# Some of a decoder layer's expert dot products are multiplied on GpSimd and summed on ScalarE

## The chip, the cores and the metric

The kernel runs on all 8 cores of one Trainium2 chip. Each core computes 64 of the 512 tokens of one layer, and no core talks to another. The time is that of the slowest core, in microseconds (us) on the device. A core has TensorE (matmuls, PE in the profile), VectorE (DVE), ScalarE (ACT), GpSimd (POOL), a queue for plain transfers (SyncE, SP) and 16 DMA engines that bring data from HBM. GpSimd also issues the gathers here: transfers whose source rows are picked by a list of indices.

## The reference

One layer: attention and a short convolution side by side, then an expert mixer (PEER). The part that matters here is the mixer:

```python
q = jnp.einsum('bld,df->blf', x, w_query).reshape(B, L, PEER_HEADS, 2, D_KEY // 2)
s1 = jnp.einsum('blhd,nd->blhn', q[..., 0, :], keys1)
s2 = jnp.einsum('blhd,nd->blhn', q[..., 1, :], keys2)
v1, i1 = lax.top_k(s1, PEER_TOPK)          # 16 of 128, for each of 8 heads
v2, i2 = lax.top_k(s2, PEER_TOPK)
...                                        # 16 best pairs: expert = i1 * 128 + i2
gate = jax.nn.softmax(best, axis=-1)
...
ue, ve = u[eb], v[eb]                      # rows of 1024 floats out of 16384
act = jax.nn.gelu(jnp.einsum('bthkd,btd->bthk', ue, xb))
return jnp.einsum('bthk,bthkd->btd', gb * act, ve)
```

The result is added to the stream and normed once more. Each token reads 8 x 16 = 128 experts, each with one row of `u` and one of `v`, all in float32.

## The kernel before

The first third of the span holds the norm, the projections, attention, the convolution and the output projection. Their weights come through SP's queue. Then the mixer starts. The 128 partitions hold 64 tokens twice, once for each head of a pair, so there are four pairs of heads with 16 experts each: 64 "rows". Row n is one gather on GpSimd's queue. It brings, for each partition, the 8 KB of one expert (`u` and `v` side by side), 1 MB in all, into slot n % 14 of `ring`. Later rows have half and quarter gathers at the end. From row 32 on a gather skips experts that another half has already (`fetched`).

The life of a row: GpSimd issues its gather once the slot is free (`v_added` of row n - 14, counted by TensorE). When it has landed, VectorE multiplies the `u` half with the tokens, which lie in PSUM (`Q[0]`), and sums: one instruction with a sum (`dot_rows`, L1426). After four rows (a group) ScalarE applies gelu (`gelu_of`), VectorE multiplies with the gates (`weigh`), ScalarE spreads each weight over a diagonal (`diag_of`, `w_diag`), and TensorE adds diagonal times `v` half to the result in PSUM (`add_rows`).

Rows 32 to 55 are paired: where a token of the other half needs the same expert, its share is computed from the row that is there. Who shares with whom is found by a matching (`mark_keys` to `match_mates`, `turn_mates`, `route_gates`, `match_gates`). In a paired row VectorE does a second dot (L1432) with the mate's token, fetched by TensorE (`fetch_mates`), and adds its weight to the diagonal (L1450). `fetch_mates` multiplies with `token_parts`, the tokens split into a rounded part and, in the lower half, its remainder (`part_tokens`: two passes of VectorE, L1471 and L1472).

The order on each engine is that of the code: each engine's block is a list written by hand, and semaphores are the only other tie. `route_gates` issues 24 matmuls, whose outputs fill four PSUM banks, between `turn_mates` and the rows of group 6 (24 to 27).

## Time and profile before

| | |
|---|---|
| median of 3 runs | 282.32 us (282.15 to 282.32) |
| the profiled execution | 281.14 us |
| its span, slowest core (core 6) | 279.3 us |
| spans of all cores | 276.5 to 279.3 us |
| VectorE busy | 217.9 us, 78% |
| TensorE busy | 215.2 us, 77% |
| ScalarE busy | 86.6 us, 31% |
| GpSimd busy | 73.1 us, 26% |
| moved by DMA | 88.52 MB, mean 317 GB/s |
| of that the gathers' queue (q0) | 63.71 MB, 67.0% of the DMA engines' time |

The span runs from the first to the last instruction of a core, and the execution's time has 1.84 us more around it. A busy share is an average over stages. DMA shares are of all 16 engines. An engine's idle time is put down to whoever released it last.

### The profile page before, as it was taken

How to read it: one execution, taken by the hardware profiler on the slowest of the kernel's cores; microseconds unless marked ns; L12 is line 12 of the kernel's file. 1: busy time of each engine (PE TensorE's matmuls, PEld its weight loads, DVE VectorE, ACT ScalarE, POOL GpSimd, SP SyncE). 2: the span in 40 equal slices, each digit the busy share in tenths (PEclk: the TensorE clock that was granted, in tenths of full speed). 3: DMA queues.
4: the chain of work that ended last, by engine and by line, in shares of the span. 5: the costliest groups of instructions: out<-in, count | busy, mean ns of one | idle time of the engine just before them, and what ended most of it. 6: DMA issues, size and time to landing. Idle time of an engine off the chain costs nothing.

```text
span 279.3 us, 3952 instructions; the slowest of 8 cores (276.5 to 279.3 us)
## 1 busy us (share of the span) xinstructions
PE 215.2 (77%) x1254; PEld 111.0 (40%) x1254; DVE 217.9 (78%) x710; ACT 86.6 (31%) x239; POOL 73.1 (26%) x82
## 2 busy tenths in 40 slices
PE   7899999999994673774387918999477966965793
PEld 3676445556863540222255303963112312211220
DVE  3556674454599989799989999977999999999471
ACT  3337335521222352139683013210012012012124
POOL 1110000000167405273002526116314424425000
PEclk9999999999999599596558968659859779779779
DMA  5999999999989999999999999999999999999940
GB/s 137 302 327 305 349 322 332 337 347 345 332 291 299 344 340 334 347 341 348 336 343 347 338 340 309 334 339 321 348 347 334 351 340 337 352 340 325 302 173 38
DMA packets 16535, 88.52 MB, mean 317 GB/s; under 512 B 2621, under 2 KB 3901, under 8 KB 7413
## 3 DMA queue, kind: packets, MB, share of 16 engines
q0 software_dynamic: 9520, 63.71, 67.0%
q1 hardware_dynamic: 6996, 24.57, 26.7%
q8 instruction: 10, 0.16, 0.2%
q14 instruction: 9, 0.07, 0.1%
HBM read 91.41 MB, written 0.26 MB: 328 GB/s over the span
## 4 chain that ended last, share of the span: by engine, by line
PE 31%; DVE 25%; DMA 21%; issue 11%; ACT 7%; POOL 2%; SPq 2%; DVEq 0%; POOLq 0%; ACTq 0%
PE Q L464 28%; DMA ring<-experts,expert 10%; DMA ring<-experts,fetched 8%; DVE products L1432 4%; DVE ring L1426 3%; DMA x<-x_cols 3%; DVE y_rows L1510 3%; POOL ring L1114 2%; ACT marks L887 2%; DVE y_rows L1426 2%; DVE oh L1488 1%; DVE topi L1342 1%; ACT w_diag L887 1%; ACT L887 1%; SPq L411 1%
## 5 line engine op out<-in xcount | busy, mean ns | idle before, releaser
L464 PE MATMUL Q<-ring,w_diag 128*64 128x512 f32 x256 | 76.7, 733 | 30.5 <-ACT w_diag L887 24.1
L1114 POOL DMA_INDIRECT ring<-experts,expert x32 | 33.7, 1053 | 108.6 <-DVE expert L1367 57.5
L464 PEld LDWEIGHTS Q<-ring,w_diag 128*64 128x64 f32 x256 | 19.3, 162 | 72.6 <-issue 36.9
L1114 POOL DMA_INDIRECT ring<-experts,fetched x30 | 31.3, 1042 | 54.1 <-PE Q L464 47.3
L1426 DVE CUSTOM_DVE_ANT_0 ring<-ring,Q 128x1024 f32<-128x1024 f32 x32 | 37.3, 1217 | 2.0 <-DMA ring<-experts,expert 2.0
L1426 DVE CUSTOM_DVE_ANT_0 y_rows<-ring,Q 128x1024 f32<-128x1024 f32 x28 | 34.1, 1217 | 1.8 <-DMA ring<-experts,fetched 1.6
L887 ACT ACTIVATE acts<-dots,ss 128x4 f32<-128x4 f32 (+2 forms) x18 | 5.3, 297 | 87.4 <-DVE dots L1426 87.4
L1432 DVE CUSTOM_DVE_ANT_0 products<-ring,Q 128x1024 f32<-128x1024 f32 x24 | 29.2, 1217 | 2.2 <-PE Q L464 2.1
L464 PE MATMUL Q<-token_parts,mate_rows 128*128 128x512 f32 x48 | 20.4, 520 | 3.6 <-DVE mate_dots L1432 3.6
L887 ACT ACTIVATE w_diag<-small_t,weight 128x64 f32<-128x64 f32 x62 | 16.6, 337 | 17.7 <-DVE weight L1443 12.7
L464 PEld LDWEIGHTS Q<-token_parts,mate_rows 128*128 128x128 f32 x48 | 8.8, 225 | 24.8 <-issue 14.8
L464 PE MATMUL Q<-wq,hT 128*64 128x128 f32 x256 | 16.5, 288 | 0.0
L464 PEld LDWEIGHTS Q<-wq,hT 128*64 128x64 f32 x256 | 15.1, 146 | 1.7 <-issue 1.6
L464 PE MATMUL Q<-w_conv,x 128*32 128x512 f32 (+1 forms) x96 | 15.6, 600 | 0.0
L464 PE MATMUL Q<-w_first_t,x 128*128 128x160 f32 (+2 forms) x96 | 14.4, 325 | 0.9 <-DVE x L1169 0.7
L887 ACT ACT_TABLE_LOAD x10 | 12.8, 1283 | 0.9 <-PEq L1682 0.7
L464 PEld LDWEIGHTS Q<-w_first_t,x 128*128 128x128 f32 (+1 forms) x96 | 10.9, 171 | 5.0 <-issue 2.9
L464 PE MATMUL Q<-marks,oh 128*128 128x256 bf16 x32 | 7.6, 418 | 4.3 <-ACT marks L887 4.3
L1169 DVE TENSOR_SCALAR x<-x,small_t 128x528 f32<-128x528 f32 x8 | 4.0, 495 | 8.3 <-ACT sq L887 8.3
L464 PE MATMUL Q<-gate_halves,mate_rows 128*128 128x64 f32 x48 | 9.7, 399 | 0.7 <-ACT mate_rows L887 0.7
L464 PEld LDWEIGHTS Q<-gate_halves,mate_rows 128*128 128x128 f32 x48 | 9.5, 309 | 0.9 <-ACT mate_rows L887 0.9
L1510 DVE SCALAR_TENSOR_TENSOR y_rows<-small_t,key,Q 128x128 f32<-128x128 f32 x32 | 8.7, 347 | 0.0
(266 smaller groups left out, 310.7 us busy)
## 6 DMA issues: line engine op xcount, KB each, us to landing
wq<-w_query SPq DMA_DIRECT2D x8, 1024.0 KB, 21.1
w_conv<-w_conv SPq DMA_DIRECT2D x12, 512.0 KB, 14.2
x<-x_cols SPq DMA_DIRECT2D x8, 264.0 KB, 7.3
w_out_conv<-w_out SPq DMA_DIRECT2D x2, 1024.0 KB, 21.8
w_out_att<-w_out SPq DMA_DIRECT2D x2, 1024.0 KB, 24.6
w_first_t<-w_first SPq DMA_DIRECT2D x8, 208.0 KB, 7.5
w_uq_t<-w_uq SPq DMA_DIRECT2D x1, 768.0 KB, 10.8
ring<-experts,expert POOLq DMA_INDIRECT x32, 23.3
```

The costliest lines, as they stand in the source:

```text
L411: sp.dma_start(w_first[:, k, :], wfirst_d[k]).then_inc(wfirst_loaded[k], 16)
L464: return nc.tensor.matmul(out, lhsT, rhs, start=start, stop=stop)
L887: return nc.scalar.activation(to, src, f, **kw)
L1114: nc.gpsimd.indirect_dma_start(ring[:, n % SLOTS, :], None, experts_d, bass.IndirectOffsetOnAxis(ap=index, axis=0), bounds_check=NK * NK - ...
L1169: V.tensor_scalar(x[:, k, 0:L], x[:, k, 0:L], vec(V_G1, k), None, ALU.mult).then_inc(x_ready, 1)
L1342: return V.max_index(idx, vals, values)
L1426: V.tensor_tensor_reduce(out=to, in0=row, in1=Q[0][:, :], scale=1.0, scalar=0.0, op0=ALU.mult, op1=ALU.add, accum_out=dots[:, p, j:j + 1]) ...
L1432: V.tensor_tensor_reduce(out=products[1], in0=row, in1=Q[2 + s % 2][:, :], scale=1.0, scalar=0.0, op0=ALU.mult, op1=ALU.add, accum_out=mat ...
L1488: V.tensor_tensor(oh2[:, gs, :], iota_bf[:, :].unsqueeze(1).broadcast_to(shape), key2_bf[:, gs].unsqueeze(2).broadcast_to(shape), ALU.is_e ...
L1510: V.scalar_tensor_tensor(picked[:, g % PART, :], iota[:, 0:NK], key2[:, g:g + 1], cell_banks[i % 4][:, NK * j:NK * (j + 1)], ALU.is_equal, ...
```

## The change

There are three parts.

1. Twelve rows are "multiplied apart": 20, 21, 24, 25, 28, 29 and every fourth from 32 to 52. GpSimd multiplies their `u` half with a copy of the tokens in SBUF (`token_rows`, since GpSimd works from SBUF), right after the issue of the gather eight rows later. For rows under 32 the product goes back into the ring, for the others into one of two buffers (`apart`). ScalarE then sums each product with a copy that accumulates, ahead of the group's gelu. VectorE skips these dots. ScalarE makes `token_rows`, and it also makes the first, rounded `token_parts`, which VectorE did. The first dots now wait for ScalarE's copy (`rows_kept`) and not for the matmul.
2. `route_gates` is cut: 6 matmuls (one bank) ahead of group 6 and 18 behind it. VectorE's `match_gates` waits bank by bank, and takes 6, not 4, ahead of weighing group 7.
3. Some semaphores in the front are merged (`pads_set` into `constants_set`, two into `latents_squared`).

```diff
+ROUTED = 6
+APART = 1
+def multiplied_apart(n):
+    return 20 <= n < ROWS - PART and n % FOUR < (2 if n < FIRST_MATCHED else APART)
...
+        def product_of(n):
+            return ring[:, n % SLOTS, 0:D] if n < FIRST_MATCHED else apart[:, (apart_before(n) - len(INPLACE)) % 2, :]
...
-            def route_gates():
+            def route_gates(a, b):
                 pe.wait_ge(match_copied, mates_copied(MAINS // FOUR))
-                for s in range(MAINS):
+                for s in range(a, b):
                     last = mm(routed_gates(s), mate_rows[:, s, :].bitcast(f32), gate_halves[:, :, :].rearrange("p h n -> p (h n)"), True, True)
-                last.then_inc(match_summed, 1)
+                    if s % ROUTED == ROUTED - 1 or s == MAINS - 1:
+                        last.then_inc(match_summed, 1)
...
             turn_mates()
-            route_gates()
+            route_gates(0, ROUTED)
             add_rows(*GROUPS[BEFORE - 2])
+            route_gates(ROUTED, MAINS)
...
             def gelu_of(n):
                 p, part = group_at(n)
-                sc.wait_ge(u_dotted, GROUPS[n][1])
+                for i in range(*GROUPS[n]):
+                    if multiplied_apart(i):
+                        sc.wait_ge(multiplied, apart_before(i) + 1)
+                        act(product_of(i), product_of(i), ACT.Copy, accum_out=dots[:, p, i % TOPK:i % TOPK + 1]).then_inc(row_summed, 1)
+                if apart_before(GROUPS[n][1]):
+                    sc.wait_ge(row_summed, apart_before(GROUPS[n][1]))
+                sc.wait_ge(u_dotted, dotted_before(GROUPS[n][1]))
...
             act(final_gain[:, :], bank(3, 0), ACT.Copy).then_inc(rows_kept, 1)
+            sc.wait_ge(x2_done, 1)
+            act(token_rows[:, :], Q[0][:, :], ACT.Copy).then_inc(rows_kept, 1)
             gate_of(0)
             gate_of(1)
             take_query(2)
             gelu_of(0)
             diag_of(0)
+            act(token_parts[:, :], token_rows[:, :], ACT.Copy, scale=ss2[:, 2:3]).then_inc(rows_kept, 1)
             take_query(3)
...
+            def multiply(n):
+                pool.wait_ge(row_loaded[n % SLOTS], landed(n))
+                if n == APARTS[0]:
+                    pool.wait_ge(rows_kept, 2)
+                if apart_before(n) >= len(INPLACE) + 2:
+                    pool.wait_ge(row_summed, apart_before(n) - 1)
+                nc.gpsimd.tensor_tensor(product_of(n), ring[:, n % SLOTS, 0:D], token_rows[:, :], ALU.mult).then_inc(multiplied, 1)
...
+                if n >= PART and multiplied_apart(n - PART):
+                    multiply(n - PART)
...
-                    dve.wait_ge(row_loaded[i % SLOTS], landed(i))
-                    V.tensor_tensor_reduce(out=to, in0=row, in1=Q[0][:, :], scale=1.0, scalar=0.0,
-                                           op0=ALU.mult, op1=ALU.add, accum_out=dots[:, p, j:j + 1]).then_inc(u_dotted, 1)
+                    if not multiplied_apart(i):
+                        dve.wait_ge(row_loaded[i % SLOTS], landed(i))
+                        V.tensor_tensor_reduce(out=to, in0=row, in1=Q[0][:, :], scale=1.0, scalar=0.0,
+                                               op0=ALU.mult, op1=ALU.add, accum_out=dots[:, p, j:j + 1]).then_inc(u_dotted, 1)
+                    elif paired:
+                        dve.wait_ge(row_loaded[i % SLOTS], landed(i))
...
-                chain(V.tensor_scalar(token_parts[:, :], Q[0][:, :], ss2[:, 2:3], None, ALU.mult))
+                dve.wait_ge(rows_kept, 3)
```

What this does to the order of instructions shows best in two places. The first is GpSimd's list, which before ends with gathers only. Rows 25 to 31 are the `x7`, row 32 is the first `fetched`:

```order
L1114 DMA ring<-experts,expert 128x2048 [waits v_added,chosen]
L1114 DMA ring<-experts,expert 128x2048 [waits v_added] x7
L1114 DMA ring<-experts,fetched 128x2048 [waits v_added,match_taken]
L1114 DMA ring<-experts,fetched 128x2048 [waits v_added] x29
L1123 DMA ring<-experts,half_row 128x1024 [waits v_added] x2
```

After the change, from the product of row 20 (`rows_kept`) on, with one row of gathers ahead of it:

```order
L1166 DMA ring<-experts,expert 128x2048 [waits v_added] x4
L1153 TENSOR_TENSOR ring<-ring,token_rows 128x1024 [waits rows_kept,row_loaded6]
L1166 DMA ring<-experts,expert 128x2048 [waits v_added]
L1153 TENSOR_TENSOR ring<-ring,token_rows 128x1024 [waits row_loaded7]
L1166 DMA ring<-experts,expert 128x2048 [waits v_added] x2
L1166 DMA ring<-experts,fetched 128x2048 [waits v_added,match_taken]
L1153 TENSOR_TENSOR ring<-ring,token_rows 128x1024 [waits row_loaded10]
L1166 DMA ring<-experts,fetched 128x2048 [waits v_added]
L1153 TENSOR_TENSOR ring<-ring,token_rows 128x1024 [waits row_loaded11]
L1166 DMA ring<-experts,fetched 128x2048 [waits v_added] x3
L1153 TENSOR_TENSOR ring<-ring,token_rows 128x1024 [waits row_loaded0]
L1166 DMA ring<-experts,fetched 128x2048 [waits v_added]
```

Each product stands behind the gather eight rows later, and ahead of all further gathers: the products of rows 20 and 21 follow gathers 28 and 29, and those of rows 28 and 29 follow gathers 36 and 37.

The second place is TensorE's list around the routing of the gates. `ring,w_diag` are the result's matmuls (two for each row), `gate_halves,mate_rows` is the routing, `token_parts,mate_rows` fetches mates. Before:

```order
L464 MATMUL Q<-ring,w_diag 64x512 x16
L464 MATMUL Q<-ident_bf,mate_at 128x128 x24
L464 MATMUL Q<-gate_halves,mate_rows 128x64 x24
L464 MATMUL Q<-ring,w_diag 64x512 x12
L464 MATMUL Q<-token_parts,mate_rows 128x512 x4
L464 MATMUL Q<-ring,w_diag 64x512 x2
L464 MATMUL Q<-token_parts,mate_rows 128x512 x2
```

After:

```order
L496 MATMUL Q<-ring,w_diag 64x512 x16
L496 MATMUL Q<-ident_bf,mate_at 128x128 x24
L496 MATMUL Q<-gate_halves,mate_rows 128x64 x6
L496 MATMUL Q<-ring,w_diag 64x512 x8
L496 MATMUL Q<-gate_halves,mate_rows 128x64 x18
L496 MATMUL Q<-ring,w_diag 64x512 x4
L496 MATMUL Q<-token_parts,mate_rows 128x512 x4
L496 MATMUL Q<-ring,w_diag 64x512 x2
```

Eighteen of the 24 routing matmuls have moved behind the eight matmuls of rows 24 to 27.

## Rows read from the trace of the kernel before

**Rows 1.** The page: its head, and the DMA line of its 40 slices.
```profile
span 279.3 us, 3952 instructions; the slowest of 8 cores (276.5 to 279.3 us)
...
DMA  5999999999989999999999999999999999999940
```

**Rows 2.** Stretches: busy us (x instructions) by engine, PEclk, DMA share, GB/s.
```profile
90.00:240.00 150.00, 104.96 (x497) 50.26 (x498) 137.79 (x443) 45.33 (x135) 51.31 (x49) 0.75 0.99 339
240.00:264.00 24.00, 17.18 (x54) 4.96 (x50) 20.46 (x46) 3.43 (x13) 7.94 (x8) 0.84 0.99 330
```

**Rows 3.** The chain of waits, 244 to 280 us: start, us, what.
```profile
244.83 23.28 DMA ring<-experts,fetched
...
268.24 1.22 DVE products L1426
```

**Rows 4.** Waits after 200 us, core 6: total us, times, longest.
```profile
DVE products L1426 <- DMA ring<-experts,fetched: 3.3, 2, 1.8
```

**Rows 5.** The same view of core 3.
```profile
DVE products L1426 <- DMA ring<-experts,fetched: 0.6, 1, 0.6
```

**Rows 6.** GpSimd's gathers issued at 126.55 and 127.89 us, tile ring.
```profile
DMA to landing us min/median/max: 32.1/33.1/34.0
```

**Rows 7.** Timeline of GpSimd: start, us, instruction, idle before and releaser.
```profile
127.89 1.05 POOL L1114 DMA_INDIRECT ring<-experts,expert  x1 [0.30 <-issue]
150.78 0.99 POOL L1114 DMA_INDIRECT ring<-experts,expert  x1 [21.84 <-PE Q L464]
...
155.31 0.99 POOL L1114 DMA_INDIRECT ring<-experts,expert  x1 [2.25 <-PE Q L464]
...
172.42 1.96 POOL L1114 DMA_INDIRECT ring<-experts,fetched  x1 [0.31 <-issue]
...
174.68 0.99 POOL L1114 DMA_INDIRECT ring<-experts,fetched  x1 [0.30 <-issue]
...
187.69 0.99 POOL L1114 DMA_INDIRECT ring<-experts,fetched  x1 [12.02 <-PE Q L464]
```

**Rows 8.** Groups by line and form, several engines: total us, mean ns, idle before.
```profile
L1426 DVE CUSTOM_DVE_ANT_0 ring<-ring,Q 128x1024 f32<-128x1024 f32 x32 | 37.3, 1217 | 2.0 <-DMA ring<-experts,expert 2.0
...
L464 PE MATMUL Q<-gate_halves,mate_rows 128*128 128x64 f32 x48 | 9.7, 399 | 0.7 <-ACT mate_rows L887 0.7
...
L887 ACT ACTIVATE marks<-oh,own_id 128x1024 bf16<-128x1024 bf16 x4 | 4.6, 1143 | 1.5 <-DVE oh L1488 1.5
...
L1102 POOL COPY own_x<-x 128x64 f32<-128x64 f32 x8 | 2.5, 312 | 14.3 <-DMA x<-x_cols 14.3
...
L1471 DVE TENSOR_SCALAR token_parts<-Q,ss 128x1024 fp32r<-128x1024 f32 x1 | 1.3, 1279 | 0.0
...
L1097 POOL IOTA distance<- 128x128 int32 x1 | 0.2, 225 | 0.0
...
L1100 POOL IOTA own_ids<- 128x32 int32 x1 | 0.1, 144 | 0.0
```

**Rows 9.** The gather issued at 155.31 us, tile ring.
```profile
DMA to landing us min/median/max: 15.5/15.5/15.5
```

**Rows 10.** The gather issued at 174.68 us, tile ring.
```profile
DMA to landing us min/median/max: 24.9/24.9/24.9
```

**Rows 11.** Timeline of VectorE, 169.9 to 174 us.
```profile
170.02 3.50 DVE L1543 TENSOR_TENSOR mate_at<-tokens_bf,mate_token 128x1024 bf16<-128x1024 bf16 x3
```

**Rows 12.** Stretches of ten us and their mean from 160 to 260, columns as before.
```profile
160.00:260.00 100.00, 74.46 (x258) 30.16 (x260) 92.14 (x234) 16.75 (x57) 36.69 (x36) 0.77 0.99 337
130.00:140.00 10.00, 4.53 (x25) 2.64 (x23) 9.52 (x35) 7.41 (x23) 0.00 (x0) 0.50 1.00 343
150.00:160.00 10.00, 8.53 (x60) 3.34 (x56) 9.90 (x71) 1.36 (x5) 5.47 (x6) 1.00 0.98 344
190.00:200.00 10.00, 7.99 (x32) 2.63 (x28) 7.91 (x15) 0.00 (x0) 6.32 (x7) 1.00 0.99 330
200.00:210.00 10.00, 6.50 (x13) 1.94 (x14) 9.59 (x23) 1.56 (x6) 0.98 (x1) 0.50 0.99 348
```

More of the change, by code:

```diff
@@ L98, in group_at, with apart_before, dotted_before @@
     return first // TOPK, slice(first % TOPK, (last - 1) % TOPK + 1)
+def multiplied_apart(n):
+    return 20 <= n < ROWS - PART and n % FOUR < (2 if n < FIRST_MATCHED else APART)
+APARTS = [n for n in range(ROWS) if multiplied_apart(n)]
+INPLACE = [n for n in APARTS if n < FIRST_MATCHED]
+def apart_before(n):
+    return sum(i < n for i in APARTS)
+def dotted_before(n):
+    return n - apart_before(n)
 def landed(n):
@@ L469, in _ @@
                 mm(bank(3, 1), junk[:, 0:128], junk[:, 0:512], True, True)
-            pe.wait_ge(pads_set, 1)
+            pe.wait_ge(constants_set, 3)
             for k in range(KD):
```

51 lines of the change are left out of this document (29 added, 22 removed).

## The prediction

> **What bounds the kernel now.** I read four views in this order: the page's head and slices, stretches of the span, the end of the chain of waits, and the gathers from issue to landing.
>
> The slowest core spans 279.3 us and the fastest 276.5, so all cores tell one story. The page's DMA line reads 9 in nearly every slice [rows 1]. Over 90 to 240 us the stretches show VectorE busy for 137.79 of 150 us, and the DMA engines at a share of 0.99 and 339 GB/s; up to 264 us the share is still 0.99 [rows 2]. Two resources are full, and the question is which one holds the other up.
>
> The end answers it. The last long piece of the chain is the landing of the gather issued at 244.83 us: it takes 23.28 us, and VectorE starts that row's dot at 268.24 [rows 3], having waited 3.3 us for this landing and one before it [rows 4]. This is row 61, the last whole row. What follows (the dots of rows 61 to 63, gelu, scalings, matmuls, the final norm) takes 279.3 - 268.2 = 11.1 us. On core 3 VectorE idles least, and even there it waited 0.6 us for a landing [rows 5]. So time = landing of row 61 + 11.1 us.
>
> When does row 61 land? At 339 GB/s a row of 1 MB takes about 3.1 us. Gathers take 15.5, 24.9 and 34.0 us from issue to landing [rows 6, 9, 10], so most of that is queueing behind five to eleven rows, and a gather issued earlier only queues longer. What could move row 61 is a hole in the queue. The thinnest place I found is behind GpSimd's longest pause: row 25 is issued at 127.89 and lands 34.0 us later, at 161.9; row 26 is issued at 150.78 [rows 6, 7]. Even there the DMA engines held 11.1 us of work. There is no hole to fill.
>
> **The change part by part.** Products on GpSimd: rows 20, 21, 24, 25, 28, 29 and 32, 36, 40, 44, 48, 52, so 12.
> Removed from VectorE: 12 dots of 1.22 us, 14.6 us, and one of the two passes of part_tokens, 1.28 us [rows 8]: 15.9 us, all before row 56.
> Added to ScalarE: 12 sums over 1024 elements and two copies of the tokens. Its one form of 128x1024 costs 1143 ns [rows 8], so about 14 x 1.14 = 16 us, and reading out the sums on top. ScalarE is busy for 45.33 of 150 us in the main stretch [rows 2] and has room. The first copy stands ahead of the first dots, the second ahead of take_query(3): they can hold up early rows by 1.14 us each, under a cover of 11.1 us or more. If that cover were gone they would cost 2.3 us.
> Added to GpSimd: 12 products of 128x1024. No row shows one. From below: VectorE's product with sum, 1.22 us. From above: GpSimd's copy of 128x64 takes 312 ns; sixteen times that is 5.0 us, and twice for two inputs 10.0. Between: its iotas of 128x128 and 128x32 take 225 and 144 ns [rows 8], so 0.84 ns an element for one stream; three streams of 1024 elements are 2.6 us. I take 2.6, because a slope leaves out the fixed part of which the 312 ns mostly consist, and keep 1.2 and 10.0.
>
> The GPSIMD Engine Reference of the Trainium skill, section 3.1, has 4497 ns for a two-input tensor_tensor of 2048 fp32 elements. Half of that, 2.25 us, is an estimate by that page; no run here has shown it yet. The sum by it would be the same.
>
> Behind a product the next gathers queue, and each product also waits for its own row, eight behind the gather just issued. While it waits, eight gathers are outstanding: some 8 x 2.86 = 23 us of work, as rows 37 to 61 land 2.86 us apart (row 37 at 174.68 + 24.9 = 199.6, row 61 at 268.2 [rows 3, 7, 10]). So its wait can't empty the queue; its duration could. One gather costs GpSimd 1.0 us and 0.3 of issue, 1.3 [rows 7]. From row 28 on, at 155.31, it would run like this if nothing else held it:
> row 29 at 155.31 + 1.3 + 2.6 = 159.2, while row 28 lands at 155.31 + 15.5 = 170.8 [rows 7, 9]: cover 11.6 us;
> row 38, ten gathers and six products later, at 155.31 + 13.0 + 15.6 = 183.9, or when its slot is free; row 37 lands at 199.6: cover 15.7 us, against 11.9 now, as it is issued at 187.69 [rows 7, 10].
> In the paired rows GpSimd has 4 x 1.3 + 2.6 = 7.8 us of work for four rows that land in 11.4. The queue keeps its cover, and the cost is 0.
>
> Routing of the gates. The 24 matmuls take 9.7 us [rows 8] and stand ahead of those of rows 24 to 27, for which row 38's gather waits (12.02 us [rows 7]). With 6 ahead and 18 behind, row 24's slot can be free 18/24 x 9.7 = 7.3 us sooner. TensorE's work stays the same. Gain on the path: 0, since row 38's gather has its cover already.
>
> Merged semaphores in the front (constants_set, latents_squared): the same waits, 0.
>
> The sum: row 61's landing 268.2 + 0, the tail 11.1 + 0, the span 279.3. The profiled execution took 281.14 us around that span; the median of the runs is 282.32, which is 1.18 more. On the median I forecast 282.3, no change. What changes is inside: VectorE reaches each landing earlier and waits longer for it.
>
> A row speaks against the saving itself. Beside the three mate_at instructions, which read two SBUF operands on VectorE from 170.02 for 3.50 us, a gather's issue on GpSimd took 1.96 us, not 0.99 [rows 7, 11]. The two engines can hold each other up. If each of six paired groups lost one product, 2.6 us, ahead of its w_diag additions on VectorE, 15.6 us would be given back, as much as was saved. That adds to the chance of no change.
> The SBUF — State Buffer page of the Trainium skill, "Who interferes with whom", says that a VectorE instruction with two SBUF inputs contends with a GpSimd instruction that reads SBUF, and the later one blocks for the whole of the other. By that rule the w_diag additions meet the products; the dots, whose second input is in PSUM, don't.
>
> **The rivals.**
> Faster, the DMA rate isn't fixed: from 160 to 260 us its mean is 337 GB/s, and its best ten us have 348 [rows 12]. If earlier issues held it at 348, the 104 us from 160 to 264 would shrink by 104 x (1 - 337/348) = 3.3 us: 279.0. For it: the rate varies at a share of 0.99. Against it: 130 to 140 us, with gathers that land 34 us after issue, has 343, no better than the 344 at 150 to 160, with 15.5 [rows 6, 9, 12]. Depth of the queue buys nothing there.
> Slower, contention: gathers move more slowly while GpSimd works. Place: rows 28 to 60. For it: 130 to 140 us, with GpSimd idle, has 343 GB/s, and 190 to 200, with GpSimd busy for 6.32 us, has 330 [rows 12]: 13/343 in ten us, 0.38 us lost, so 0.06 us for each us of its work. Products add 12 x 2.6 = 31 us: 1.9 us, 284.2. Against it: 150 to 160, with 5.47 us busy, has 344. It decides from the first product on, if products load the memory as issues may.
> Slower, long products: GpSimd becomes the source of the landings. Row 38 would be issued at 168.3 + 6 M for products of M us, and the queue is dry at 199.6, so the point is M = 5.2 us. Beyond it each us costs 6: M = 5.5 gives 1.7 us, 284.0, and 10.0 would give 28.7.
> It doesn't do what it says: a dot over two engines is ready later than VectorE's, so weights come no sooner. Row 29's product ends at 183.9; sum and gelu behind it end at about 185.4. VectorE, two dots and a pass ahead of today by then, waits for that in weigh(7), and some us of the saving are lost. Price: 282.3 again, as all of it is under cover.
>
> **How the numbers follow.** Forecast, with the case just named: 0.50. Higher rate: 0.28, with gains from 0.6 to 3.3 us. Contention: 0.15. Long products: 0.07. A measurement of this kernel can tell about 0.2%, 0.56 us, from no change. Faster by more than that 0.28, within it 0.50, slower 0.22. The likeliest case's own range is 281.7 to 282.9. The range reaches down to half of the rate's gain, 280.6, and up to most of the contention's price, 283.9.
>
> **What would show it.** Right: a DMA share of 0.99 at 339 GB/s from 90 to 240 us; row 61 landing at 268 +- 1 us; VectorE waiting at the end for landings 8 us or more, not 3.3; products of 2.2 to 3 us; row 38 issued before 187. Wrong in the cover: two us between 155 and 240 with a DMA share under 0.9, or gathers that land within 5 us of issue. Contention: a share of 0.99 under 336 GB/s. Wrong altogether, and faster: row 61 landing before 267 at a rate above 342 GB/s, or a tail behind it shorter than 11.1 us.

## The result, and the profile after

The change makes the kernel slower. In the comparison right behind the prediction the changed kernel takes 286.53 us (median of 4, 285.90 to 287.38) and the kernel before 282.24 (median of 4): ratio 1.0164, 95% interval 1.0145 to 1.0184. That is 2.6 us beyond the upper end of my range. Two repeats, each on another chip, gave 1.0170 (1.0134 to 1.0206) and 1.0158 (1.0118 to 1.0198). Ratios and intervals here leave disturbed runs out, so a ratio can differ a little from that of the two medians beside it.

The page of the changed kernel, its head, the busy times and the DMA line of the 40 slices:

```profile
span 284.7 us, 3985 instructions; the slowest of 8 cores (278.9 to 284.7 us)
PE 221.8 (78%) x1254; PEld 112.2 (39%) x1254; DVE 216.7 (76%) x685; ACT 101.3 (36%) x265; POOL 102.0 (36%) x94
DMA  6999999999989999999999999999999999999901
```

Cores 3 and 5 are its slowest, both at 284.7 us; the page is that of core 3. Two stretches of it (us, busy us and instructions by engine, PEclk, DMA share, GB/s), to be held against [rows 2]:

```profile
90.00:240.00 150.00, 106.08 (x480) 48.53 (x482) 130.17 (x405) 55.53 (x150) 71.52 (x56) 0.68 0.99 339
240.00:264.00 24.00, 18.48 (x52) 5.62 (x50) 20.28 (x41) 5.21 (x16) 12.81 (x11) 0.70 1.00 328
```

The DMA engines look as before: a share of 0.99 and 339 GB/s up to 240 us. Whoever reads only this line sees no change at all. VectorE has 130.17 us of work in that stretch. For the same core of the kernel before the view gives:

```profile
90.00:240.00 150.00, 104.71 (x536) 50.30 (x535) 135.85 (x445) 46.47 (x135) 49.60 (x48) 0.78 0.99 340
```

The rows differ in one thing more: TensorE's mean granted clock (PEclk) is 0.68 on core 3 now and was 0.78 before, a mean over times at 0.50 and at 1.00 as [rows 12] show them. That matters for the waits below.

The end tells the cases apart. First VectorE of the kernel before, core 3 (start, us, instruction, idle before and releaser): the dots of rows 60, 61 and 62.

```profile
265.92 1.21 DVE L1426 CUSTOM_DVE_ANT_0 y_rows<-ring,Q 128x1024 f32<-128x1024 f32 x1
267.77 1.22 DVE L1426 CUSTOM_DVE_ANT_0 products<-ring,Q 128x1024 f32<-128x1024 f32 x1 [0.63 <-DMA ring<-experts,fetched]
...
269.48 1.22 DVE L1426 CUSTOM_DVE_ANT_0 y_rows<-ring,Q 128x1024 f32<-128x1024 f32 x1
```

Then the changed kernel, core 3, the same three rows, and the gather of row 61 with its landing:

```profile
272.54 1.22 DVE L1480 CUSTOM_DVE_ANT_0 y_rows<-ring,Q 128x1024 f32<-128x1024 f32 x1
273.68 1.22 DVE L1480 CUSTOM_DVE_ANT_0 products<-ring,Q 128x1024 f32<-128x1024 f32 x1
...
275.45 1.22 DVE L1480 CUSTOM_DVE_ANT_0 y_rows<-ring,Q 128x1024 f32<-128x1024 f32 x1
...
257.30 1.03 POOL L1166 DMA_INDIRECT ring<-experts,fetched  x1 [0.16 <-issue]
...
DMA to landing us min/median/max: 9.9/9.9/9.9
```

Row 61 lands at 257.30 + 9.9 = 267.2 us, where I had it, at 268 ± 1. But its dot starts at 273.68, without any wait: the row lies there for 6.5 us. Before, the dot started at 267.77 and had waited 0.63 us for the landing. What follows it is as long as ever: 284.7 - 273.7 = 11.0 us now, 278.7 - 267.8 = 10.9 us on this core before, 11.1 us in [rows 3]. So the 5.9 us by which the dot is late are the 6.0 us of the span on this core. On this core the bound has moved from the gathers to the engines that work on the rows.

Why is VectorE late, with twelve dots less to do? Its groups by form, changed kernel, core 3 (total us, mean ns | idle before and what ended it):

```profile
L1499 DVE TENSOR_TENSOR weight<-acts,gate_kept 128x4 f32<-128x4 f32 x7 | 4.8, 691 | 0.4 <-ACT acts L921 0.4
L1495 DVE SCALAR_TENSOR_TENSOR weight<-acts,gate_inv,gate 128x4 f32<-128x4 f32 x8 | 4.5, 562 | 2.5 <-ACT acts L921 2.4
L1573 DVE TENSOR_TENSOR is_main<-other,own_id 128x24 f32<-128x24 f32 x1 | 3.1, 3074 | 0.0
L1602 DVE SCALAR_TENSOR_TENSOR gate_kept<-skip,gate_all 128x32 f32<-128x32 f32 x1 | 2.3, 2341 | 0.0
L1586 DVE SCALAR_TENSOR_TENSOR is_main<-other,is_main 128x24 f32<-128x24 f32 x1 | 2.1, 2093 | 0.0
```

In the kernel before, core 3, the two groups of weights are:

```profile
L1439 DVE SCALAR_TENSOR_TENSOR weight<-acts,gate_inv,gate 128x4 f32<-128x4 f32 x8 | 1.8, 222 | 2.3 <-ACT acts L887 2.3
L1443 DVE TENSOR_TENSOR weight<-acts,gate_kept 128x4 f32<-128x4 f32 x7 | 1.1, 158 | 0.4 <-ACT acts L887 0.4
```

The two `is_main` and `gate_kept` took 0.18 to 0.19 us each there. So eighteen small instructions take 16.8 us instead of some 3.4. The waits for ScalarE's gelu in these rows (2.4 and 0.4 us now, 2.3 and 0.4 before) have not grown: that the dots of a group are now finished by ScalarE is not what makes VectorE late. The timeline of VectorE beside GpSimd's says what does. GpSimd of the changed kernel, core 3:

```profile
159.84 1.03 POOL L1166 DMA_INDIRECT ring<-experts,expert  x1 [0.16 <-issue]
160.90 2.35 POOL L1153 TENSOR_TENSOR ring<-ring,token_rows 128x1024 f32<-128x1024 f32 x1
...
170.56 2.35 POOL L1153 TENSOR_TENSOR ring<-ring,token_rows 128x1024 f32<-128x1024 f32 x1
...
177.70 2.45 POOL L1153 TENSOR_TENSOR ring<-ring,token_rows 128x1024 f32<-128x1024 f32 x1
...
230.80 2.35 POOL L1153 TENSOR_TENSOR apart<-ring,token_rows 128x1024 f32<-128x1024 f32 x1
```

And VectorE there, the same kernel and core:

```profile
160.23 3.07 DVE L1573 TENSOR_TENSOR is_main<-other,own_id 128x24 f32<-128x24 f32 x1
...
170.87 2.09 DVE L1586 SCALAR_TENSOR_TENSOR is_main<-other,is_main 128x24 f32<-128x24 f32 x1
...
177.86 2.34 DVE L1602 SCALAR_TENSOR_TENSOR gate_kept<-skip,gate_all 128x32 f32<-128x32 f32 x1
...
230.95 1.22 DVE L1488 CUSTOM_DVE_ANT_0 products<-ring,Q 128x1024 f32<-128x1024 f32 x1 [1.85 <-PE Q L496]
...
232.10 1.09 DVE L1499 TENSOR_TENSOR weight<-acts,gate_kept 128x4 f32<-128x4 f32 x1
```

Add start and length in each pair. The instructions of VectorE end at 163.30, 172.96, 180.20 and 233.19 us, the products at 163.25, 172.91, 180.15 and 233.15: each ends 0.04 or 0.05 us after the product that it met. Three of them started 0.16 to 1.30 us after their product. The first began 0.67 us ahead of it, while GpSimd was still issuing the gather in front of the product. All eight cores of this trace have such an instruction (`is_main` on cores 2 and 3, `other` on the rest), begun 0.54 to 0.68 us ahead of the product and 2.95 to 3.08 us long. In the kernel before, core 3, `is_main` also began within a gather's issue, with no product behind it, and took its usual time (GpSimd's row first, then VectorE's):

```profile
163.65 0.99 POOL L1114 DMA_INDIRECT ring<-experts,expert  x1 [1.51 <-PE Q L464]
164.25 0.18 DVE L1517 TENSOR_TENSOR is_main<-other,own_id 128x24 f32<-128x24 f32 x1
```

So the product holds it, and can do so shortly before its own record begins. The dot at 230.95, whose second operand is in PSUM, runs beside the same product and takes its usual 1.22 us.

The second new cost stands in brackets in the row of 230.95: VectorE waited 1.85 us for TensorE. The waits of the changed kernel, core 3, from 150 to 275 us (waiting instruction <- what it waited for: total us, times, longest) have two such lines:

```profile
DVE products L1488 <- PE Q L496: 7.9, 5, 1.9
DVE y_rows L1610 <- PE Q L496: 5.8, 3, 5.2
```

Before, the same core had:

```profile
DVE products L1432 <- PE Q L464: 1.6, 1, 1.6
DVE y_rows L1553 <- PE Q L464: 1.6, 1, 1.6
```

The first line is VectorE's wait for a mate: the dot that was taken away used to run while TensorE fetched it. The second is its wait for the routed gates, of which 18 now stand behind the matmuls of group 6.

Not all of the growth is the change's. Both are waits for TensorE, and the cores of one execution differ in TensorE's mean granted clock. All cores of the changed kernel's profiled execution (the waits in us):

| core | span, us | granted clock | wait for mates | wait for routed gates |
|---|---|---|---|---|
| 0 | 278.9 | 0.859 | 3.5 | 3.3 |
| 1 | 278.9 | 0.865 | 4.0 | 4.0 |
| 2 | 282.6 | 0.802 | 7.2 | 4.6 |
| 3 | 284.7 | 0.794 | 7.9 | 5.8 |
| 4 | 281.4 | 0.848 | 3.6 | 3.5 |
| 5 | 284.7 | 0.856 | 4.2 | 4.3 |
| 6 | 281.5 | 0.848 | 4.3 | 4.3 |
| 7 | 283.9 | 0.856 | 4.2 | 4.3 |

Core 3 before had 0.853. Against it core 5, at 0.856 and just as late as core 3, waits 8.5 us instead of 3.2: 5.3 us more, where core 3 at 0.794 waits 10.5 us more. Cores 4 to 7 have something else that cores 0 to 3 have not: from 90 to 150 us VectorE stops for 4.8 to 6.5 us in all while it chooses the experts, and the profile names no other engine that it waits for. In the trace of the kernel before, cores 0 to 3 have these stops (4.6 to 6.6 us), so the change doesn't make them, and there they cost nothing: that kernel has room for them. In this trace of the changed kernel the two cores with neither a lower clock nor stops, 0 and 1, end at 278.9 us, no later than the kernel before. The room is what the change has taken away, and the cores that need it are the late ones.

### The profile page after: what moved, and what is told of

Same layout as the page of the kernel before. It is cut to its first block and busy times, and to the rows that moved or that the text cites. A ratio compares the mean times of both kernels' runs of the same rounds, so it can differ in the third digit from the quotient of the medians.

```text
span 284.7 us, 3985 instructions; the slowest of 8 cores (278.9 to 284.7 us)
## 1 busy us (share of the span) xinstructions
PE 221.8 (78%) x1254; PEld 112.2 (39%) x1254; DVE 216.7 (76%) x685; ACT 101.3 (36%) x265; POOL 102.0 (36%) x94
## 5 line engine op out<-in xcount | busy, mean ns | idle before, releaser
L496 PE MATMUL Q<-ring,w_diag 128*64 128x512 f32 x256 | 83.6, 793 | 31.3 <-ACT w_diag L921 25.7
L496 PEld LDWEIGHTS Q<-ring,w_diag 128*64 128x64 f32 x256 | 20.8, 171 | 74.4 <-issue 37.5
L1480 DVE CUSTOM_DVE_ANT_0 ring<-ring,Q 128x1024 f32<-128x1024 f32 x26 | 30.4, 1215 | 2.3 <-DMA ring<-experts,expert 2.3
L1480 DVE CUSTOM_DVE_ANT_0 y_rows<-ring,Q 128x1024 f32<-128x1024 f32 x22 | 26.7, 1216 | 0.3 <-issue 0.2
L496 PE MATMUL Q<-token_parts,mate_rows 128*128 128x512 f32 x48 | 21.2, 550 | 3.0 <-DVE mate_dots L1488 2.9
L496 PEld LDWEIGHTS Q<-token_parts,mate_rows 128*128 128x128 f32 x48 | 9.9, 246 | 26.4 <-issue 14.9
L496 PE MATMUL Q<-w_conv,x 128*32 128x512 f32 (+1 forms) x96 | 15.6, 600 | 0.0
L1153 POOL TENSOR_TENSOR ring<-ring,token_rows 128x1024 f32<-128x1024 f32 x6 | 14.2, 2373 | 0.2
L1153 POOL TENSOR_TENSOR apart<-ring,token_rows 128x1024 f32<-128x1024 f32 x6 | 14.2, 2360 | 0.2
L496 PEld LDWEIGHTS Q<-w_first_t,x 128*128 128x128 f32 (+1 forms) x96 | 11.1, 171 | 5.3 <-issue 3.4
L1610 DVE SCALAR_TENSOR_TENSOR y_rows<-small_t,mate_column,Q 128x64 f32<-128x64 f32 x24 | 5.1, 274 | 5.8 <-PE Q L496 5.8
```

Source lines behind the costliest of these rows:

```text
L496: return nc.tensor.matmul(out, lhsT, rhs, start=start, stop=stop)
L1153: nc.gpsimd.tensor_tensor(product_of(n), ring[:, n % SLOTS, 0:D], token_rows[:, :], ALU.mult).then_inc(multiplied, 1)
L1480: V.tensor_tensor_reduce(out=to, in0=row, in1=Q[0][:, :], scale=1.0, scalar=0.0, op0=ALU.mult, op1=ALU.add, accum_out=dots[:, p, j:j + 1]) ...
L1610: V.scalar_tensor_tensor(picked[:, s % PART, 0:2 * MATCHED], iota[:, 0:2 * MATCHED], mate_column[:, s:s + 1], routed_gates(s), ALU.is_equa ...
```

## The experiments

These theories went in. **A, the port:** a product on GpSimd holds up every instruction of VectorE that reads two operands in SBUF, and this gives back what the removed dots had saved. **B, the cover:** what was lost is the work that hid TensorE's fetches and routings. A third reason, **C**, was the delay of the gathers behind each product on GpSimd. Line numbers of the experiments are their own, shifted by a few from those of the changed kernel.

**Products left out.** The diff, on the changed kernel:

```
-                if n >= PART and multiplied_apart(n - PART):
-                    multiply(n - PART)
...
-                        sc.wait_ge(multiplied, apart_before(i) + 1)
-                        act(product_of(i), product_of(i), ACT.Copy, accum_out=...)
+                        sc.wait_ge(row_loaded[i % SLOTS], landed(i))
+                        act(summed_at(i), ring[:, i % SLOTS, 0:D], ACT.Copy, accum_out=...)
```

ScalarE then sums the landed row itself, so twelve of the dots are left out of the result.

> The changed kernel without GpSimd's 12 products: ScalarE sums the landed row itself (the rows 32 and later: an idle buffer), so the twelve first dots are not the reference's. All waits, the queue of gathers and TensorE's order stay. Theory A (products share a port with VectorE's operations on two SBUF operands, which took 0.7 to 3.1 us instead of 0.2 beside them, 13 us in all): without products these go back to 0.2 us, VectorE has its 16 us of room, the gathers bound again, 281.5 to 283. Theory B (what is lost is the cover: VectorE stands for TensorE's fetched mate in each paired group, 1.9 us six times, and for the routing, 5 us): 284.5 to 286.5, with VectorE's waits for TensorE as long as now. Theory C (the products hold up the gathers behind them on GpSimd): 281.5 to 283 as in A; the next run tells C from A.

It took 287.2 us on a chip where the kernel before took 287.02: ratio 0.9999 (0.9972 to 1.0026). As that chip is slower for the kernel before, too, I ran it once more.

> The run without products once more, for a chip on which the kernel before takes 282 us (in the first group it took 287.02, and this 0.9999 of it). The twelve first dots are not the reference's. Theory A (the products' lengthening of VectorE, 13 us, is what brings the loss; the lost covers alone fit into the room that twelve dots less leave): 0.997 to 1.003 of before, while the changed kernel was 1.017 of it. Rival (lost covers): 1.005 to 1.015.

282.8 us against 282.63, ratio 1.001 (0.9975 to 1.0045). The page and the groups of this run, core 3:

```profile
PE 212.8 (76%) x1254; PEld 107.0 (38%) x1254; DVE 204.2 (73%) x685; ACT 101.0 (36%) x265; POOL 73.4 (26%) x82
...
L1497 DVE SCALAR_TENSOR_TENSOR weight<-acts,gate_inv,gate 128x4 f32<-128x4 f32 x8 | 1.8, 222 | 6.0 <-ACT acts L925 6.0
L1501 DVE TENSOR_TENSOR weight<-acts,gate_kept 128x4 f32<-128x4 f32 x7 | 1.1, 159 | 0.4 <-ACT acts L925 0.4
```

VectorE's busy time is 204.2 us instead of 216.7. The products cost VectorE 12.5 us, nearly all that the twelve dots had given (the eighteen records above are longer by 13.4 us; records can overlap), and without them the whole loss is gone. VectorE waits 10.5 us for landings after 200 us on core 3: what the prediction had expected of the change. The run also says that more room would have brought nothing: with 12.5 us more of room on VectorE than the changed kernel, the time is that of the kernel before. That is the bound by the gathers which the prediction had.

**The rest alone, and one half at a time.** Here only the list of rows was changed:

```
 def multiplied_apart(n):
-    return 20 <= n < ROWS - PART and n % FOUR < (2 if n < FIRST_MATCHED else APART)
+    return False                                                 # the rest alone
+    return FIRST_MATCHED <= n < ROWS - PART and n % FOUR < APART # matched rows only
+    return 20 <= n < FIRST_MATCHED and n % FOUR < 2              # early rows only
```

> The rest of the change alone: VectorE does every first dot, GpSimd multiplies nothing, but the routing is split, and ScalarE copies and scales the tokens. If the loss is all in the products (port and cover): within 0.3% of the kernel before. If the split of the routing, at which VectorE waited 3.5 to 5 us in the changed kernel, carries part of the loss by itself: 0.4 to 1.2% slower than before.

282.62 us against 282.63, ratio 0.9997 (0.9965 to 1.0030). On core 3 (granted clock 0.793) VectorE waited 3.3 us for the routed gates, so that wait was there and cost nothing: the kernel had the room for it.

> The changed kernel with only the six matched rows 32 to 52 multiplied on GpSimd; rows 20 to 29 go back to VectorE. VectorE has six dots less than before (7.3 us), gets about 4 us back beside the products (seven weight products of 0.69 us instead of 0.16), and waits for TensorE's mates in each paired group (up to 1.9 us, six times). If the early rows carry most of the loss (their products lengthened VectorE by 9 to 10 us, by more than the 7.3 us of dots they removed): within 0.4% of the kernel before. If the lost cover in the paired groups carries it: 0.8 to 1.6% slower than before, about as the changed kernel.

282.61 us against 282.72, ratio 1.000 (0.9976 to 1.0025).

> The changed kernel with only rows 20, 21, 24, 25, 28 and 29 multiplied on GpSimd; the rows from 32 stay with VectorE. If the early rows' products cost VectorE 9 to 10 us for 7.3 us of dots: 0.6 to 1.6% slower than before, where the kernel before takes 282, and 0 to 0.6% where it takes 287. If the paired groups carry the loss: within 0.3% of before.

284.82 us against 282.72, ratio 1.0083 (1.0053 to 1.0114). The busy lines of the page's first part, core 3, of each kernel. First the rest alone:

```profile
PE 223.1 (80%) x1254; PEld 112.2 (40%) x1254; DVE 216.8 (77%) x709; ACT 88.6 (32%) x241; POOL 73.8 (26%) x82
```

Then the matched rows only:

```profile
PE 219.6 (79%) x1254; PEld 110.1 (40%) x1254; DVE 214.0 (77%) x697; ACT 94.8 (34%) x253; POOL 87.4 (31%) x88
```

Then the early rows only:

```profile
PE 209.7 (75%) x1254; PEld 105.9 (38%) x1254; DVE 219.5 (78%) x697; ACT 95.2 (34%) x253; POOL 87.2 (31%) x88
```

Twelve dots less and no products is 216.8 - 204.2 = 12.6 us, so six dots are 6.3. The matched rows' products took 214.0 - (216.8 - 6.3) = 3.5 us back, the early rows' 219.5 - 210.5 = 9.0 us. The early rows made VectorE's work longer by 2.7 us than it was with all its dots. That half alone is slower. The matched half alone is not, though VectorE waits 7.4 us for mates on core 3 (clock 0.810) and 1.8 to 4.6 us on the cores above 0.84: the lost cover fits into the room that this half makes. In the early half and in the rest alone, where VectorE has all the matched dots, it waits 0 to 1.1 us for mates on every core, at either clock (0 to 2.6 in the kernel before). So the longer wait comes with the removal of those dots, as B says. Both halves together lose twice what the early one does; that the room is used up by then is my reading.

**The product one place further up.** GpSimd's products of the matched rows meet the weights, group after group. One gather sooner, they should not:

```
-                if n >= PART and multiplied_apart(n - PART):
-                    multiply(n - PART)
+                for m in APARTS:
+                    if m + (PART if m < FIRST_MATCHED else 7) == n:
+                        multiply(m)
```

> The changed kernel with each matched row's product one place further up in GpSimd's queue, behind the gather seven rows on instead of eight. By the trace of the changed kernel it then runs at 228.4 to 230.8 instead of 230.8 to 233.2 us, beside VectorE's dots and its wait for the mate, and not beside the weights. If GpSimd's product lengthens only what has two SBUF operands, the six weights of the paired groups go from 0.7-1.1 back to 0.2 us: 1 to 4 us under the changed kernel on the same chip, if the chain goes through them. If the wait for the mate and not the weight sets the paired groups' period of 12 us, within 0.5 us of the changed kernel.

283.87 us against 282.72, ratio 1.0038 (1.0019 to 1.0057), where the changed kernel on the same chip had 1.0170. The groups, core 3:

```profile
L1500 DVE TENSOR_TENSOR weight<-acts,gate_kept 128x4 f32<-128x4 f32 x7 | 1.1, 159 | 0.4 <-ACT acts L921 0.4
...
L1153 POOL TENSOR_TENSOR apart<-ring,token_rows 128x1024 f32<-128x1024 f32 x6 | 14.3, 2379 | 0.2
```

The same six products, of the same length, and the same order of everything on VectorE, TensorE and ScalarE. Only their place among the gathers has changed, and the time falls by 287.50 - 283.87 = 3.6 us, as VectorE's busy time does by 217.2 - 213.1 = 4.1. The waits for mates are a little shorter, too: 2.1 to 3.9 us on the cores with a granted clock of 0.85 and more, against 3.8 to 4.4 in the changed kernel on that chip. This is the cleanest of the runs for theory A, and it speaks against C, since the gathers wait behind as many products.

**Products beside the kernel before.** Twelve products that nobody needs, on the kernel before. ScalarE's copy `token_rows` comes with them, and the first dots wait for it:

```
+                nc.gpsimd.tensor_tensor(apart[:, k % 2, :], token_rows[:, :], token_rows[:, :], ALU.mult).then_inc(multiplied, 1)
```

> The kernel before, with VectorE still doing every dot, and twelve GpSimd products of the same size (token_rows by itself, into a buffer that nobody reads) at the places where the changed kernel has them. Theory A: 12 products of 2.4 us lengthen what VectorE does with two SBUF operands beside them, about 13 us on an engine that had 0.6 to 4.9 us of waits for landings left after 200 us: 8 to 12 us slower than before, 290 to 295. Theory B (cover lost by the removed dots): nothing is removed here, so 282 to 283. Theory C (gathers held up by 2.4 us): 282 to 284.

288.76 us against 287.02, ratio 1.0079 (1.0042 to 1.0116): slower with nothing removed, but by a quarter of what I had written. These products read one tile twice and took 1.90 us, not 2.37, and met less: on core 3 the matched weights took 0.35 us each, the early ones 0.60, and is_main 0.18. VectorE was busy for 223.5 us there, against 217.4 in the kernel before on the first chip. And by my theory the kernel before has more room on this chip, as its gathers are slower. The direction is that of A; the size I had wrong.

**Copies for products.** In the place of each product, two copies of 1024 columns; ScalarE sums the landed rows, as in the run without products:

```
-                nc.gpsimd.tensor_tensor(product_of(n), ring[:, n % SLOTS, 0:D], token_rows[:, :], ALU.mult).then_inc(multiplied, 1)
+                for i in range(2):
+                    pool.wait_ge(multiplied, 2 * apart_before(n) + i)
+                    nc.gpsimd.tensor_copy(apart[:, 0, :], token_rows[:, :]).then_inc(multiplied, 1)
```

> In the place of each of GpSimd's twelve products, two copies of 1024 columns of token_rows, one operand in SBUF each, one after the other. ScalarE sums the raw rows, so the twelve first dots are not the reference's. If only an operation of GpSimd with two operands in SBUF takes what VectorE's small operations need: VectorE's weights, is_main and gate_kept at 0.16 to 0.22 us, and a time within 0.4% of the run without products. If any work of GpSimd of the product's length does: these operations lengthened to 0.5 to 3 us as in the changed kernel, and 1.2 to 1.8% slower than before. If the delay of the gathers behind it counts: small operations as before, but 1% slower.

282.96 us against 282.63, ratio 1.002 (0.998 to 1.0061). The groups, core 3:

```profile
L1505 DVE TENSOR_TENSOR weight<-acts,gate_kept 128x4 f32<-128x4 f32 x7 | 3.1, 449 | 0.4 <-ACT acts L925 0.4
L1579 DVE TENSOR_TENSOR is_main<-other,own_id 128x24 f32<-128x24 f32 x1 | 1.0, 1043 | 0.0
...
L1159 POOL COPY apart<-token_rows 128x1024 f32<-128x1024 f32 x24 | 25.0, 1041 | 0.8
```

My first expectation fell in its mechanism, though the time is the one that it gave: a copy, with a single input in SBUF, lengthens VectorE's instructions too, and is_main now takes 1.04 us, just the length of one copy. So GpSimd need not read two operands. GpSimd is busy as long as before in sum (two copies are 2.1 us, a product 2.4), but VectorE's busy time is 211.5 us, not 216.7: it waits for one instruction to end, and a shorter one ends sooner. The run speaks against C as well: the gathers stand behind GpSimd's work for nearly as long as behind the products, and the time is that of the run without products. What an instruction of GpSimd does to VectorE that only writes to SBUF is open; the variant that was to show it asked for more SBUF than is left and never ran.

**Products in four pieces.** If that is so, shorter products should cost less:

```
+                for a in range(0, D, D // PIECES):
+                    cols = slice(a, a + D // PIECES)
+                    last = nc.gpsimd.tensor_tensor(product_of(n)[:, cols], ring[:, n % SLOTS, cols], token_rows[:, cols], ALU.mult)
+                last.then_inc(multiplied, 1)
```

> The changed kernel with each product of GpSimd in four instructions of 256 columns instead of one of 1024 (2.37 us). If an operation of VectorE with two operands in SBUF waits until the one instruction that GpSimd is in is done: each of the lengthened ones (0.7 to 3.1 us) falls to 0.8 us or less, VectorE's busy time from 217 to 204-209 us, and the time to 0.998-1.006 of the kernel before, where the changed kernel takes 1.017. If it waits for all that GpSimd has queued, or if each piece costs it again: 1.012 or more, as now.

285.63 us against 285.80, ratio 0.9995 (0.9971 to 1.0019), but on a chip that is slow for the kernel before. So once more, beside the changed kernel:

> The products in four instructions of 256 columns again. VectorE's busy time was 213.5 to 215 us with them (217 with whole ones, 204 without any), so a quarter of the price is off, and the lengthened ones are 0.3 to 0.7 us instead of 0.7 to 3.1. On a chip with the kernel before at 282: 1.000 to 1.006, below the changed kernel by 3 us or more. If the pieces only hid behind the slower gathers in the last group: 1.010 or more.

283.91 us against 282.92, ratio 1.0037 (1.0008 to 1.0067).

> The changed kernel once more, beside the next two on one chip. Where the kernel before takes 282 to 283: 1.014 to 1.020 of it, as twice so far. Where it takes 285.5 to 287: 1.001 to 1.008, since the changed kernel has a bound of its own at 286.5 to 287.5 us; if its ratio is 1.014 or more there too, the two are not bound by different things and the theory of the gathers falls.

287.54 us against the same 282.92, ratio 1.0158 (1.0118 to 1.0198). Pieces take three quarters of the loss away. The groups with pieces, core 3:

```profile
L1506 DVE TENSOR_TENSOR mate_weight<-mate_acts,mate_gate 128x4 f32<-128x4 f32 x6 | 3.3, 556 | 0.0
L1503 DVE TENSOR_TENSOR weight<-acts,gate_kept 128x4 f32<-128x4 f32 x7 | 2.1, 305 | 0.4 <-ACT acts L922 0.4
...
L1590 DVE SCALAR_TENSOR_TENSOR is_main<-other,is_main 128x24 f32<-128x24 f32 x1 | 0.7, 675 | 0.0
...
L1156 POOL TENSOR_TENSOR ring<-ring,token_rows 128x256 f32<-128x256 f32 x24 | 16.6, 728 | 0.2
```

Of these small ones none is longer than a piece by much, but mate_weight, which stands right behind the weight, now meets the next piece: 556 ns instead of 151. The w_diag additions behind it are lengthened too (344 ns in the mean, not 283). VectorE's busy time was 213.4 to 215.5 us on the eight cores, only about 2 less than with whole products (215.0 to 218.4 in the changed kernel beside it), and the time fell by 3.6. So not all of the gain is in that sum; how much of it comes from where the waits fall, I didn't separate.

**Pieces and the earlier place together.**

> Four pieces, and the matched rows' products one gather sooner, out of the weights' way. If the gathers hold every version that has room on VectorE (the run without products took 1.001, the rest alone 0.9997): 0.997 to 1.002 of the kernel before. If room on VectorE is worth something beyond that: 0.990 to 0.996, and then it would beat both kernels.

283.13 us against 282.92, ratio 1.0003 (0.9980 to 1.0025). No version with room on VectorE came below the kernel before; this one, the rest alone and the run without products end at its time. VectorE waits for landings at the end on every core of these three (2.9 us here on core 3, 5.5 in the rest alone): the gathers hold them.

**The changed kernel once more, and the chips.**

> The changed kernel itself, to have it on the chip of the other runs of this group. In the first group of runs the kernel before took 287.02 us instead of 282.24 and its gathers moved 328 to 336 GB/s instead of 339 to 343. Theory: the kernel before is bound by the gathers and follows their rate, the changed one by the chain of VectorE and TensorE and does not. So where the kernel before takes 282, this is 1.012 to 1.020 times it; where it takes 287, 1.000 to 1.007 times it (286.5 to 289). Rival: both are slowed alike, and the ratio is 1.014 to 1.018 on either chip.

287.50 us against 282.72, ratio 1.0170. Together with the third run this leaves open what it does on a chip where the kernel before takes 287, as none of those had it.

**The routing put back.**

```
-            route_gates(0, ROUTED)
+            route_gates(0, MAINS)
             add_rows(*GROUPS[BEFORE - 2])
-            route_gates(ROUTED, MAINS)
```

> The changed kernel with all 24 of TensorE's gate routings again ahead of the matmuls of group 6, as in the kernel before. If the split of the routing (18 of them behind 6.75 us of group 6's matmuls, where VectorE's gate_halves waited 5.22 us at 192.75 us) costs time, this is 1 to 4 us under the changed kernel: 282.5 to 285.5. If the time is lost in the rows that GpSimd multiplies, as I think, it is within 0.6 us of the changed kernel: 286.0 to 287.1. If an early wait is later caught up because the rows' rhythm decides, also that.

288.15 us against 287.02, ratio 1.0031 (1.0003 to 1.0059), without the changed kernel beside it, and above both of my ranges. VectorE's wait for the routed gates was 0.5 us or less, and its wait for mates 7.8 to 9.8 us on all cores: the wait has moved. What the split costs in time this run alone doesn't tell. I tried it again on the version with the earlier place:

> The changed kernel with the matched rows' products one gather sooner (1.0038 of before in the last group) and the 24 routings whole ahead of group 6 again. The early rows' products and their 9 us on VectorE stay. If VectorE's wait of 4 to 5 us for the split routing is on the path: 1 to 3 us less than with the split, that is 0.995 to 1.001 of before. If what follows makes up for it: within 0.2% of 1.0038.

283.83 us against 282.63, ratio 1.0013 (0.9967 to 1.0059), where the version with the split had 1.0038 on another chip. VectorE's wait for the routed gates was gone (0.0 to 0.7 us), and on six of the eight cores its wait for mates was longer, 8.7 to 10.3 us; on the other two it was 1.7 and 1.8. The interval holds both answers. What the split costs while VectorE has no room is not settled; that it costs nothing while it has room, the rest alone shows.

**The third row for the first.**

```
-    return 20 <= n < ROWS - PART and n % FOUR < (2 if n < FIRST_MATCHED else APART)
+    return 20 <= n < ROWS - PART and (n % FOUR < 2 if n < FIRST_MATCHED else n % FOUR == 2)
...
+                    if m + (PART if m < FIRST_MATCHED else 5) == n:
```

> The changed kernel with the rows 34, 38, ... 54 multiplied instead of 32, 36, ... 52, each behind the gather five rows on, at the place in GpSimd's queue that was out of the weights' way. The first row's main dot stands again between the last mate dot and the mate for which VectorE waited. If that lost cover costs something: VectorE's wait for TensorE's mates falls from 3.4-6.0 us to 1 or 2, and the time to 0.998-1.002 of before, against 1.0038 with the first rows at the same place. If only the early rows' products (9 us on VectorE) are left to cost: 1.003 to 1.005 as there. If a row has not landed five gathers on, GpSimd waits for it and holds the gathers behind it up: 1.005 to 1.02.

285.46 us against 285.80, ratio 0.9984 (0.9962 to 1.0005), the lowest of all, and still within what can't be told from no change. It ran on a chip where the kernel before has more room, so it can't be held against the 1.0038. VectorE's wait for mates was 2.1 to 3.1 us on the cores at 0.85 and more, and 4.5 and 5.2 on the two at 0.81, hardly less than the 2.1 to 3.9, and 5.6 and 6.0 at 0.80, with the first rows sooner. GpSimd waited 4 to 16 us in all for rows that had not landed. Of its three expectations none is borne out clearly. What the cover alone is worth stays open.

## Why the prediction was wrong

**The bound before.** Right: it is the gathers. The run without products, with the most room on VectorE, took the same time as the kernel before. And on chips where that kernel takes 285.8 and 287.0 us, 1.3% and 1.7% over 282.24, the rows come in more slowly: from 90 to 240 us 332 to 335 GB/s on the first of them, in the run with four pieces, and 330 to 332 on the second, in the run without products, against 338 to 340 for the kernel before on the first chip.

**Products of 2.6 us.** Right: 2.37 us on the row, within 2.2 to 3. Neither the bound of 1.2 nor that of 10.0 was near. The working behind it was partly luck: by the same 0.84 ns for an element and stream a copy of 1024 columns, two streams, would take 1.7 us, and it took 1.04. The GPSIMD Engine Reference of the Trainium skill, section 3.1, led to an estimate of 2.25 us; the row is 5% over it.

**The queue of gathers.** Right: a share of 0.99 and 339 GB/s up to 240 us, and row 61 lands at 267.2 us. GpSimd's delays cost nothing there. On core 3 row 29's product starts at 181.38 and ends at 183.74 (183.9 by my sum), and row 38's gather is issued at 186.98, where I had put it before 187, after waiting 3.25 us for TensorE.

**ScalarE's 16 us.** Right: 101.3 us instead of 86.5, and the rest alone, which has both copies, is not slower. Its sums took 1.04 us.

**15.9 us removed from VectorE.** Too high. The runs with and without the twelve dots differ by 12.6 us, and the kernel before and the rest alone by 0.6 on core 3 (217.4 and 216.8): 13.2 in all. I had multiplied 12 by 1.217 us, but rows that follow each other start 1.14 us apart, as the timeline after shows (272.54, 273.68): the ends overlap. That explains 0.9 us of the 2.7; the rest I can't place.

**The step that failed** is the last sentence of the sum, "VectorE reaches each landing earlier and waits longer for it". It waited less: not 8 us at the end, but none. Two terms were missing from it.
First, the 12.5 us that the products take back. I had seen the row that speaks for it, even priced it at up to 15.6 us, and then counted it as a further reason for no change, since it was no more than what was saved. I had it in the wrong place, too. I named the w_diag additions; on core 3 none of them was lengthened by a whole product (283 ns in the mean), but weights of both kinds, is_main twice (once, with `other` beside it, on cores 0, 1 and 4 to 7) and gate_kept were, and 9.0 of the 12.5 us came from the products of rows 20 to 29, whose neighbours on VectorE I had not looked at. The rule that I quoted from the SBUF — State Buffer page of the Trainium skill, "Who interferes with whom", fits: two inputs in SBUF on VectorE against an instruction of GpSimd that reads SBUF. By these runs a copy is enough. In three of the four pairs shown the one that came later was held until 0.04 or 0.05 us behind the end of the other. In the fourth, and in its like on all eight cores, VectorE's instruction was held although its record begins first. I should have carried it through the list of VectorE, each such instruction against the place of each product.
Second, the waits for TensorE, 7.9 and 5.8 us instead of 1.6 and 1.6: 10.5 us on core 3, of which about half goes with that core's lower clock, if core 5's 5.3 us are taken for the rest. I had asked of each edit what hides it, but of the removed dot not what it hid.

Take both on core 3, up to the start of row 61's dot. VectorE is busy for 211.8 us instead of 212.5: the work removed, 13.2 us, against the work given back, 12.5. It is idle for 61.9 us instead of 55.3: the 10.5 us of waits for TensorE, less 3.9 us of others. The others are above all the stops while it chooses the experts, which this core had before (7.1 us in five waits) and doesn't have in the second trace; against them stand 2.3 us of new waits for the first rows' landings and 1.3 for TensorE in the first norm. Together, 6.6 - 0.7 = 5.9 us, the delay of row 61's dot. What could take it was small: core 3 had 0.6 us of waits for landings at the end [rows 5]. I had read that line as a sign that the gathers bound every core. It also said that on this core VectorE was nearly as late as they were, and that any term on the wrong side would show.

**The rivals.** The one that came nearest is contention, but by another mechanism: I had the gathers' rate in mind, and that stayed at 339. "It doesn't do what it says" had the right feeling, as the weights of a group come no sooner, but held it to be under cover. The forecast's 0.50 and the rival's 0.15 both rested on the gathers staying the bound.

## What to carry to other kernels

Work moved to GpSimd is not free for VectorE: for each instruction there, list what VectorE has with two operands in SBUF at that time, and price each meeting at what is left of GpSimd's instruction, however small the other is, or here at up to 0.7 us more where the other begins just ahead of it. If they meet, move GpSimd's instruction past its neighbour in the queue, or cut it into pieces: here either took three quarters of the loss away. And a full DMA queue at a constant rate tells nothing of who waits: look whether the rows are awaited or lie there, and of work that goes, ask what ran under it. Before a wait for TensorE is put down to a change, hold cores of the same granted clock against each other.

## What the runs showed of the hardware

- An instruction of 0.18 us on VectorE took 3.07 us, and on all eight cores one such instruction took 2.95 to 3.08 us. It began 0.54 to 0.68 us before the product that it ended with, while GpSimd was issuing a gather. In the kernels without products (before, the rest alone, products left out) such instructions run within a gather's issue in 0.15 to 0.22 us. So the issue alone doesn't hold VectorE up; a product right behind it does.
- A GpSimd copy of 128x1024 float32 takes 1.04 us, a product 2.37, one of a tile with itself 1.90. A product of 256 columns takes 0.73 us, more than a quarter.
- Chips differ: over five groups of runs the kernel before took 282.6 to 282.9 us on three chips, 285.8 on one and 287.0 on one. Where the bound lies decides what a change costs, so kernels to be compared belong on the same chip.
